# Seven more landing slots for weights from attention on, and the last MLP's sums copied by ScalarE

## The diff under test

Three 1024-wide slots (`more_w`) are placed behind the tiles of the first MLP; two tiles of the first norms (`unit_rows`) and the two of the residual (`x_tok`) become slots once they have been read. Pieces 108 to 114 are the first in the seven; from piece 115 on a piece follows the one sixteen before. Apart from that, the copy of a group's sums to `up_rows` stands in ScalarE's program, behind the silu of the group before, and no longer in VectorE's.

```diff
--- before.py
+++ after.py
@@ -170,6 +170,14 @@
     return sum(1 for m in range(n + 1) if on_vector(m) == on_vector(n))
 
 
+MORE_FROM = P_Q + 6
+
+
+def raw_before(n):
+
+    return n - 9 if n < MORE_FROM else n - 16 if n >= MORE_FROM + 7 else None
+
+
 def encoder_trunk(nc, xT, x_rows, cT, params, consts, own_consts, ada_w, proj_w, lora_a, pair_w, gate_w, sel_w, rw_o,
                   up0, down0, at_kv, at_q, at_o, up1, down1, y):
     ctx = ExitStack()
@@ -217,6 +225,7 @@
 
         split_w = at(0, "split_w", [P, NSPLIT, 2, D], F32R)
         raw_w = at(RAW_AT, "raw_w", [P, NRAW, D])
+        NMORE = 7
 
 
         first_units = [at(u * KT * UNIT, f"first_unit{u}", [P, KT, UNIT]) for u in range(4)]
@@ -290,7 +299,17 @@
         unit_rows = area("unit_rows", [P, NTILE, D])
         gated_row = area("gated_row", [P, D])
         squares = area("squares", [P, D])
+        more_w = area("more_w", [P, 3, D])
         top = max(top, area.end)
+
+
+        raw_slots = [raw_w[:, r] for r in range(NRAW)] + [more_w[:, r] for r in range(3)]
+        raw_slots += [unit_rows[:, g] for g in range(NTILE)] + [x_tok[:, g] for g in range(NTILE)]
+        raw_slot, raw_turn = [], []
+        for n in range(NPIECE):
+            new = n if n < NRAW else NRAW + n - MORE_FROM if MORE_FROM <= n < MORE_FROM + NMORE else None
+            raw_slot.append(raw_slot[raw_before(n)] if new is None else new)
+            raw_turn.append(raw_turn[raw_before(n)] + 1 if new is None else 1)
 
 
         area = Area(0)
@@ -361,7 +380,7 @@
         c_in, ct_in, rest_in, own_in, x_in, pt_in = (sem(n) for n in ("c_in", "ct_in", "rest_in", "own_in", "x_in", "pt_in"))
         rows_in, lora_in, pair_in, gate_in, parts_in, stored = (sem(n) for n in (
             "rows_in", "lora_in", "pair_in", "gate_in", "parts_in", "stored"))
-        piece_in = [sem(f"piece_in{r}") for r in range(NRAW)]
+        piece_in = [sem(f"piece_in{r}") for r in range(NRAW + NMORE)]
         late_in = [sem(f"late_in{s}") for s in range(2)]
 
         w_hi, w_lo_pool, w_lo_dve, w_used = (sem(n) for n in ("w_hi", "w_lo_pool", "w_lo_dve", "w_used"))
@@ -500,11 +519,16 @@
 
             def load(n):
                 if n >= NRAW:
-                    wait_lows(sp, n - NRAW)
+                    if raw_before(n) is not None:
+                        wait_lows(sp, raw_before(n))
+                    elif raw_slot[n] == NRAW + 3:
+                        sp.wait_ge(turned, 4)
+                    elif raw_slot[n] == NRAW + 5:
+                        sp.wait_ge(own_mm, 1)
                 elif n < BATCH:
 
                     sp.wait_ge(unit_done, n + 1)
-                sp.dma_start(raw_w[:, n % NRAW], sources[n]).then_inc(piece_in[n % NRAW], 16)
+                sp.dma_start(raw_slots[raw_slot[n]], sources[n]).then_inc(piece_in[raw_slot[n]], 16)
 
             def load_unit(u):
                 if u >= BATCH + 2:
@@ -1260,9 +1284,9 @@
 
             def high(n):
 
-                act.wait_ge(piece_in[n % NRAW], 16 * (n // NRAW + 1 + (n % NRAW < BATCH)))
+                act.wait_ge(piece_in[raw_slot[n]], 16 * (raw_turn[n] + (raw_slot[n] < BATCH)))
                 wait_free(act, n)
-                A(split_w[:, piece_part[n], 0], raw_w[:, n % NRAW], ACT.Copy).then_inc(w_hi, 1)
+                A(split_w[:, piece_part[n], 0], raw_slots[raw_slot[n]], ACT.Copy).then_inc(w_hi, 1)
 
             def unit_out(u, b, o):
 
@@ -1647,6 +1671,10 @@
                         middle_taps(j - 1)
                     if x == 3 and j:
                         silu_of(j - 1)
+                act.wait_ge(w_used, P_UP1 + 4 * j + 4)
+                if j >= 2:
+                    act.wait_ge(up_tr, j - 1)
+                A(up_rows[0:NT, j % 2], ps[0:NT, 2 + j % 4, :], ACT.Copy).then_inc(up_in, 1)
             middle_taps(GROUPS - 1)
             silu_of(GROUPS - 1)
             for n in range(P_DOWN1 + 3, NPIECE):
@@ -1662,7 +1690,7 @@
 
                 if on_vector(n):
                     dve.wait_ge(w_hi, n + 1)
-                    V.tensor_tensor(split_w[:, piece_part[n], 1], raw_w[:, n % NRAW], split_w[:, piece_part[n], 0].bitcast(F32),
+                    V.tensor_tensor(split_w[:, piece_part[n], 1], raw_slots[raw_slot[n]], split_w[:, piece_part[n], 0].bitcast(F32),
                                     ALU.subtract).then_inc(w_lo_dve, 1)
 
             def mod_batch(b, where):
@@ -2176,10 +2204,6 @@
                     gated_group(j - 1)
                 low(P_UP1 + 4 * j + 5)
                 low(P_UP1 + 4 * j + 6)
-                dve.wait_ge(w_used, P_UP1 + 4 * j + 4)
-                if j >= 2:
-                    dve.wait_ge(up_tr, j - 1)
-                V.tensor_copy(up_rows[0:NT, j % 2], ps[0:NT, 2 + j % 4, :]).then_inc(up_in, 1)
             outer_taps(GROUPS - 1)
             gated_group(GROUPS - 1)
             for n in range(P_DOWN1 + 3, NPIECE):
@@ -2196,7 +2220,7 @@
 
                 if not on_vector(n):
                     pool.wait_ge(w_hi, n + 1)
-                    G.tensor_tensor(split_w[:, piece_part[n], 1], raw_w[:, n % NRAW], split_w[:, piece_part[n], 0].bitcast(F32),
+                    G.tensor_tensor(split_w[:, piece_part[n], 1], raw_slots[raw_slot[n]], split_w[:, piece_part[n], 0].bitcast(F32),
                                     ALU.subtract).then_inc(w_lo_pool, 1)
 
             G.memset(parts[:], 0.0).then_inc(cleared, 1)
```

## The computation

```python
def _conv_ffn(h, w_up, conv_w, conv_b, w_down):
    u, gv = jnp.split(h @ w_up, 2, axis=-1)
    u = conv_w[0] * _shift_prev(u) + conv_w[1] * u + conv_w[2] * _shift_next(u) + conv_b
    return (jax.nn.silu(u) * gv) @ w_down

def _trunk(x, c, P):
    ...
    for l in range(DEPTH):
        mod = sc @ P['ada_w'][l] + P['ada_b'][l]
        sh_m, sc_m, g_m, sh_f, sc_f, g_f = (m[:, None, :] for m in jnp.split(mod, 6, axis=-1))
        h = _rmsnorm(x, ng[0]) * (1 + sc_m) + sh_m
        ...
        x = x + g_m * _rmsnorm(out, ng[1])
        h = _rmsnorm(x, ng[2]) * (1 + sc_f) + sh_f
        f = _conv_ffn(h, P['ffn_up'][l], P['ffn_conv_w'][l], P['ffn_conv_b'][l], P['ffn_down'][l])
        x = x + g_f * _rmsnorm(f, ng[3])
```

## Baseline

| what | before |
|---|---|
| time, median of 3 (range) | 936.5 us (933.39 to 938.08) |
| the profiled execution's own time | 937.51 us |
| its span, slowest core (all cores) | 935.6 us (917.3 to 935.6) |
| TensorE, VectorE, ScalarE, GpSimd busy | 83%, 58%, 48%, 14% |
| low halves on VectorE, all (line 1665) | 174 of 1235 ns |
| high halves on ScalarE, all (line 1265) | 184 of 1054 ns |
| DMA, mean over the span | 169 GB/s |

### Profiler output for the unedited kernel

How to read it: one execution, slowest core, us unless ns; L and a number is a source line. 1 busy time by engine, 2 the same in 40 slices (tenths; PEclk the granted TensorE clock), 3 DMA queues, 4 the chain that set the end, 5 groups by cost and what they waited for, 6 DMA issues and landing times.

```text
span 935.6 us, 22384 instructions; the slowest of 8 cores (917.3 to 935.6 us)
## 1 busy us (share of the span) xinstructions
PE 780.5 (83%) x9670; PEld 605.8 (65%) x9670; DVE 539.6 (58%) x1013; ACT 447.0 (48%) x815; POOL 130.5 (14%) x182
## 2 busy tenths in 40 slices
PE   3799975778899888988895999999996768488886
PEld 1499964456576665766574999999884636344443
DVE  0387846534354544644335877776445655589985
ACT  1455442333354434542335555555436644676764
POOL 0000014331423324231000000000002332000000
PEclk9889997898897989999798899999997989799998
DMA  8996431643535335353132466655660434478881
GB/s 263 332 326 210 137 135 59 199 141 112 195 99 200 119 131 173 122 186 137 51 142 64 152 183 184 182 180 180 205 201 23 136 135 136 133 257 281 292 280 70
DMA packets 37826, 157.72 MB, mean 169 GB/s; under 512 B 4448, under 2 KB 6304, under 8 KB 31200
## 3 DMA queue, kind: packets, MB, share of 16 engines
q1 hardware_dynamic: 37728, 156.29, 51.2%
HBM read 155.85 MB, written 0.26 MB: 167 GB/s over the span
## 4 chain that ended last, share of the span: by engine, by line
PE 39%; DVE 11%; ACT 5%; issue 2%; POOLq 0%; POOL 0%; ACTq 0%; DVEq 0%
PE ps L1080 6%; DVE split_w L1665 5%; PE ps L1180 5%; PE ps L1118 5%; PE ps L1119 5%; PE ps L1120 5%; PE ps L938 2%; PE ps L1247 2%; ACT split_w L1265 1%; PE ps L588 1%; PE ps L925 1%; PE ps L884 1%; ACT squares L1499 1%; DVE up_rows L2182 1%; PE ps L1211 1%
## 5 line engine op out<-in xcount | busy, mean ns | idle before, releaser
L1665 DVE TENSOR_TENSOR split_w<-raw_w,split_w 128x1024 fp32r<-128x1024 f32 x174 | 212.9, 1235 | 64.3 <-ACT split_w L1265 63.0
L1265 ACT ACTIVATE split_w<-raw_w 128x1024 fp32r<-128x1024 f32 x184 | 192.9, 1054 | 77.2 <-PE ps L1080 30.8
L1118 PE MATMUL ps<-h_hi,split_w 128*128 128x256 f32 x352 | 100.0, 284 | 0.0
L1119 PE MATMUL ps<-h_lo,split_w 128*128 128x256 f32 x352 | 99.6, 283 | 0.0
L1120 PE MATMUL ps<-h_hi,split_w 128*128 128x256 f32 x352 | 99.6, 283 | 0.0
L1247 PE MATMUL ps<-split_w,ho_hi 128*66 128x512 f32 x176 | 58.0, 412 | 12.8 <-DVE split_w L1665 9.3
L1118 PEld LDWEIGHTS ps<-h_hi,split_w 128*128 128x128 f32 x352 | 67.7, 192 | 0.4 <-DVE h_lo L2028 0.4
L1119 PEld LDWEIGHTS ps<-h_lo,split_w 128*128 128x128 f32 x352 | 67.6, 192 | 0.0
L1120 PEld LDWEIGHTS ps<-h_hi,split_w 128*128 128x128 f32 x352 | 67.6, 192 | 0.0
L639 PE MATMUL ps<-x_split,split_w 128*128 128x256 f32 x192 | 56.3, 293 | 7.0 <-DVE x_split L1705 7.0
L1277 ACT ACTIVATE unit_row<-ps 128x256 f32<-128x256 f32 x48 | 18.2, 380 | 87.8 <-PE ps L588 79.0
(11 more groups left out here) (308 smaller groups left out, 1612.7 us busy)
## 6 DMA issues: line engine op xcount, KB each, us to landing
raw_w<-in_up SPq DMA_DIRECT2D x88, 512.0 KB, 4.6
late_unit<-in_ada_w SPq DMA_DIRECT2D x40, 1024.0 KB, 5.8
raw_w<-in_down SPq DMA_DIRECT2D x44, 512.0 KB, 4.7
raw_w<-in_proj_w SPq DMA_DIRECT2D x24, 512.0 KB, 10.6
first_unit<-in_ada_w SPq DMA_DIRECT2D x8, 1024.0 KB, 19.6
raw_w<-in_rw_o SPq DMA_DIRECT2D x8, 512.0 KB, 3.9
raw_w<-in_at_q SPq DMA_DIRECT2D x8, 512.0 KB, 3.5
raw_w<-in_at_o SPq DMA_DIRECT2D x8, 512.0 KB, 4.8
```

The source lines that it names most:

```text
L1118: mm(bank(up_bank(t, x)), wh[:, o:o + P], h_hi[:, k], start=(k == 0), stop=False)
L1119: mm(bank(up_bank(t, x)), wh[:, o:o + P], h_lo[:, k], start=False, stop=False)
L1265: A(split_w[:, piece_part[n], 0], raw_w[:, n % NRAW], ACT.Copy).then_inc(w_hi, 1)
L1665: V.tensor_tensor(split_w[:, piece_part[n], 1], raw_w[:, n % NRAW], split_w[:, piece_part[n], 0].bitcast(F32), ALU.subtract).then_inc(w_lo ...
```

## Expected

VectorE was taken to bound the last MLP's up projection, at 7.29 us a group. Nine copies of 0.60 us leaving its path sum to 5.4 us, with little from the slots themselves; forecast 931.0 us, between 927.0 and 935.0.

## Timing with the edit

Faster: a run takes 0.83% less time than it did.

| what | before | after |
|---|---|---|
| time, median | 935.0 us (4 runs, the first three those of the table above) | 926.55 us (4 runs) |
| ratio, 95% interval | | 0.9917 (0.989 to 0.9944) |
| span of the profiled execution, slowest core | 935.6 us | 924.3 us |
| last MLP, from the scaling of its input rows (`unit_own`) to the issue of the output's store, lowest and highest of the 8 cores | 127.5 to 127.6 us | 120.7 to 120.9 us |

The kernel became faster by 8.45 us between the medians; the interval leaves 5.2 to 10.3 us. The last MLP is shorter by 6.6 to 6.9 us on every core.

The account below looks back on a forecast made before the run.

Parts of the forecast that it names:

- nine copies of 0.60 us: Last MLP's up projection: the copy stands in the chain in nine of eleven groups, so moving it saves 5.4 us.
- TensorE stops waiting for the copy: Last MLP's up projection: TensorE no longer waits for the copy before it turns the sums; no size given.
- about 6.7 was forecast: Up projection of the last MLP: a group of four weight pieces goes from 7.29 to about 6.7 us.
- the next bound: Up projection, after VectorE: TensorE, busy 16.8 to 17.0 of 20 us, bounds a group at about 6.1 us.
- 32.03 us of TensorE: Down projection behind the last up projection: 32.03 us of TensorE, staying as it is.
- the room that was forecast: ScalarE in an up projection group: about 5.0 us busy, 5.6 with the copy, still below VectorE and TensorE.
- the rival way: Up projection: the copy delays ScalarE's next split and silu 0.6 us in eleven groups; about 943 us, no separate chance.
- cover: The seven slots: remove little themselves, but help feed 6.7 us groups, which ask 313 GB/s of 326 when full.

## Review

### Why the prediction was right, and where its sum was not

**The cause.** In the kernel before, VectorE's work of a group filled 7.29 us end to end, with one wait of 0.38 us for ScalarE's silu, and the copy of the sums was 0.60 us of that. With the copy on ScalarE a group took 6.80 us, and the last group's sums, which had waited 3.3 us in PSUM for VectorE, were copied at once; each of the two is about half of the gain. With nine slots kept and only the copy moved to ScalarE, the kernel took 928.57 us beside 933.41 for the kernel before (ratio 0.9932, 0.9901 to 0.9964), and the last MLP fell from 127.5 to 120.8 us, as in the full change. With sixteen slots and the copy left on VectorE that MLP stayed at 127.6 us. The direction and the mechanism that were forecast, VectorE relieved of a copy that lay on the path, are borne out.

**The size was too small.** The forecast was 931.0 us, a gain of 5.5 from 936.5, with a range down to 927.0. The measured 926.55 us lies 0.45 below that range; the gain was 8.45 us beside a median of 935.0. The sum behind it was nine copies of 0.60 us, 5.4 us: eight in the steady groups, 4.8 us, and the last. Measured in the last MLP, the steady groups gave 3.7 us and the last copy 3.1. That 5.4 comes as near as it does to the 6.7 us of the whole MLP is luck in part, since one term was too large and the other too small. One by one:

- *The last copy was priced like the others.* The sum gave it 0.60 us; it was worth 3.1. With ScalarE making only the last group's copy and VectorE the other ten, the last MLP took 124.4 us in place of 127.5. Before the change the last group's sums stood in PSUM at 890.77 us, but the copy stood in VectorE's program behind the gating of the group before and two splits, and began at 894.08. The Trainium skill says the same as a rule: "ScalarE/VectorE/GpSimdE queues are strict FIFO" (PSUM — Partial Sum Buffer, section Engine vs sequencer instructions). The trace agrees: the copy's input was there 3.3 us (890.77 to 894.08) before the copy began. TensorE waited 4.04 us for it. That wait stands in the waits of the trace before (who waited for whom: us in total, times, longest us), below; the forecast said that TensorE stops waiting for the copy, without a price.

```profile
PE ps L1234 <- DVE up_rows L2182: 4.0, 1, 4.0
```

TensorE was held up because in its own program the turn of the last sums stands ahead of the whole down projection, not because the down projection needed it yet. The first piece of the down projection meets products of the first group, and before the change VectorE had split it by 889.73 us. In the timeline after, TensorE multiplies by that piece (line 1204) before the last group's taps begin (line 1660):

```profile
883.54 1.12 PE L1204 MATMUL ps<-split_w,f_hi 128*66 128x512 f32 x4
...
883.77 0.70 ACT L1660 ACTIVATE conv<-ps,pt 128x64 f32<-128x64 f32 x2 [0.56 <-PE ps L1258]
```

Whether a later place for that turn would have hidden part of the 4.04 us with the copy left on VectorE was not run.

- *A steady group gave back 0.48 us, not 0.60.* It went to 6.80 or 6.81 us, where about 6.7 was forecast, with TensorE's 6.1 us of busy time as the next bound. The next bound was no engine's busy time but a round over three engines. VectorE's splits did close up by 0.6: the stretch of four splits with the copy between them took 5.22 us before (833.50 to 838.72) and takes 4.62 after. But then VectorE waits for ScalarE's middle taps. In the timeline after, below, its four splits end at 860.88 us, and ScalarE's taps end at 860.87, so its own taps start only then, at 860.90; before, ScalarE's taps had ended at 838.12, half a us early, and VectorE's overlapped the split before them by 0.08 us. The wait for the silu is the same 0.38 us as before. VectorE's line alone would come to 6.69 us (7.29 less 0.60; an estimate from these times, no run separated the two); the round, which the chain of waits after follows from ScalarE's split at 859.22 over its taps and silu, VectorE's gating and split, and TensorE to ScalarE's split at 866.02, takes 6.80.

```profile
856.26 4.62 DVE L1693 TENSOR_TENSOR split_w<-raw_w,split_w 128x1024 fp32r<-128x1024 f32 x4
...
859.22 1.06 ACT L1289 ACTIVATE split_w<-raw_w 128x1024 fp32r<-128x1024 f32 x1 [1.32 <-PE ps L1271]
860.19 0.68 ACT L1660 ACTIVATE conv<-ps,pt 128x64 f32<-128x64 f32 x2
...
860.90 0.48 DVE L2180 SCALAR_TENSOR_TENSOR conv<-ps,pt,conv 128x64 f32<-128x64 f32 x2
...
862.20 0.59 ACT L1677 ACTIVATE up_rows<-ps 66x512 f32<-66x512 f32 x1
862.27 0.29 DVE L2191 TENSOR_TENSOR conv<-conv,ps 128x128 f32<-128x128 f32 x1 [0.38 <-ACT conv L1665]
```

- *The down projection did not stay as it was, but came out even.* It was taken as 32.03 us of TensorE. From the last turn to the store it went from 37.3 to 37.6 us. TensorE starts it earlier and at the full clock, and then waits 1.44 us for VectorE's split of its fourth piece.

**ScalarE had the room that was forecast.** It was put at 5.0 us busy in a group and 5.6 with the copy. The copy takes 0.59 us there, in place of 0.68 for the same instruction on VectorE, and with a second such copy in each group the groups stayed at 6.81 us and the time at 925.73 us. So the rival way, in which the copy holds up ScalarE's next split and silu, is refuted by measurement. The Trainium skill (Perfetto Trace Analysis, section Optimizing Scalar/DVE Operations) gives access overheads of about 125 ns for VectorE and 51 ns for ScalarE on PSUM, and suggests ScalarE where VectorE is saturated; the 0.09 us between the two copies agrees with that in direction. An estimate from that page's two figures is 0.07 us; it calls them engine-busy times and puts the profiled latency at about twice as much, so the sizes can be compared only roughly.

**The slots were rightly called cover, and the cover was not needed, by a small margin.** The full rate of the DMA engines was put at 326 GB/s by their busy share (297 GB/s at 0.91). That was no fixed limit: the same division gives 308 to 318 GB/s with nine slots and the faster groups, where they moved 305 to 312 GB/s at 0.98 to 0.99 busy, and 353 in a stretch after the change with 325 GB/s at 0.92. With nine slots loads landed after 6.1 us at the median, and no engine waited for one; but in the down projection the tightest landed 0.4 us before ScalarE split its piece, where sixteen slots leave 12.3 us or more on every core. Sixteen slots with the copy left on VectorE gave a ratio of 0.9973 (0.9946 to 0.9999), without a stretch that was shorter on all cores.

**What stays open.** The last MLP accounts for 6.7 of the 8.45 us. The other 1.7 are within the interval (5.2 to 10.3 us), and most of them may lie in what is compared: over 31 runs the kernel before had a median of 933.41 us in place of 935.0, and the mean span of the eight cores fell by 6.8 us, from 926.2 to 919.4 over three runs of the change. In the profiled executions attention was short, about 80 in place of 83 us, on 6 of 8 cores after and on 2 before, but also on 6 with nine slots and the copy moved, and on 4 and 4 in two other runs with sixteen slots; why a core takes the one or the other, and whether the slots gain up to some 1 us there, was not settled.

### What to carry to other kernels

When an instruction leaves an engine that sets the pace, price it twice: once for the steady loop, and once for the last round, where whatever stands ahead of it in its engine's program delays the engine that waits for it. Then look at what that engine's own program has put behind the wait: here it was the down projection, whose first inputs were ready. A wait that the profile shows once, long, at the end of a loop (here 4.04 us) is a term of the sum of its own. In the steady loop subtract not the instruction's time but the distance to the next chain that ends as late, here 0.48 of 0.60 us.

### What the runs showed of the hardware

DMA engines that show 0.99 busy need not hold anything up: with nine slots they fed groups of 6.80 us at 305 GB/s. The strain showed in landing times of up to 9.7 us. From the issue of a load to ScalarE's split of its piece there were 10.2 us or more in the up projection, but only 8.6 or more in the down projection, where a piece is used every 1.4 us, and the tightest load landed 0.4 us ahead of its split (each load paired with the split of its piece, all cores).

TensorE's clock paid for the wait at the loop's end. The windows of the kernel before, around its idle 4 us, and one of the kernel after at the same place (the last three numbers are the granted clock, the DMA share and the GB/s):

```profile
890.40:894.80 4.40, 0.37 (x2) 0.00 (x0) 3.91 (x8) 0.44 (x2) 0.00 (x0) 1.00 0.88 254
894.80:900.00 5.20, 5.19 (x19) 3.02 (x20) 3.40 (x9) 3.19 (x6) 0.00 (x0) 0.67 0.61 196
```

```profile
882.60:888.00 5.40, 4.63 (x22) 2.62 (x22) 4.75 (x12) 2.54 (x7) 0.00 (x0) 1.00 0.92 325
```

After 4.04 us without a matmul the granted clock of the next 5.2 us was 0.67, that is partly at 1.2 in place of 2.4 GHz; with 0.68 us of idle it stayed at 1.00. The full clock did not shorten the end here: from the last turn to the store it took 37.6 us in place of 37.3, with a wait of 1.44 us for VectorE's split in it.
